# Eight PSUM banks dealt out anew in the attention stage: three pairs for scores, one bank for outputs, one for projections

### Which function is being tuned?

```
def diff_attention(q, k, v, lam, rel_table):              # first mixer, 4 heads, 2 maps
        s = jnp.einsum('bqhmd,bkhmd->bhmqk', qb, kf) * scale
        s = jnp.where(rel >= 0, s + bias[None, :, None], NEG)
        pm = jax.nn.softmax(s, axis=-1)
        w = pm[:, :, 0] - lam * pm[:, :, 1]
        return jnp.einsum('bhqk,bkhe->bqhe', w.astype(v.dtype), v)
...
def mla_attention(q_nope, q_rope, k_nope, k_rope, v):     # second mixer, 8 heads
        s = (jnp.einsum('bqhd,bkhd->bhqk', qn, kn) + jnp.einsum('bqhr,bkr->bhqk', qr, kr)) * scale
        pm = jax.nn.softmax(jnp.where(rel >= 0, s, NEG), axis=-1)
        return jnp.einsum('bhqk,bkhd->bqhd', pm.astype(v.dtype), v)
...
        y = (gates[:, :, 0] * ((oa * jax.nn.silu(a_z)) @ w_br_a[l])
             + gates[:, :, 1] * ((ob * jax.nn.silu(b_z)) @ w_br_b[l])
             + gates[:, :, 2] * ((oc * jax.nn.silu(c_z)) @ w_br_c[l]))
        x = x + rms_norm(y @ w_out[l], norm_post[l])
        x = x + jax.nn.sigmoid(x @ w_ple_gate[l]) * (p[l] @ w_ple_proj[l])
```

### What was edited?

Jobs of the first two mixers deal their score pieces round three pairs (banks 0-1, 2-3, 4-5), put all outputs in bank 6 and all projection units in bank 7. A unit now waits until the one before it has been emptied (before: the one before that), and the first product of a group of outputs waits until the group before it has been read. VectorE reads a group of outputs after the first reduction of a job (before: after all reductions of a job, in the first mixer one job later). The third mixer keeps pairs 0 and 2 for scores and banks 4 and 5 for outputs; the projection units go to bank 7 there too.

```diff
--- before.py
+++ after.py
@@ -547,7 +547,7 @@
 
     def o_bank(n):
 
-        return 4 + (n % 2 if JOBS[n][0] == "c" else (n // (2 if JOBS[n][0] == "a" else 4)) % 2)
+        return 4 + n % 2 if JOBS[n][0] == "c" else 6
 
     def gate_of(st, hd):
 
@@ -579,12 +579,12 @@
 
     def unit_bank(u):
 
-        return UPOS[u] % 4 if UPOS[u] < 8 else 6 + UPOS[u] % 2
+        return UPOS[u] % 4 if UPOS[u] < 8 else 7
 
     def unit_ahead(u):
 
         pos = UPOS[u]
-        return ALLU[pos - 4] if 4 <= pos < 8 else ALLU[pos - 2] if pos >= 10 else None
+        return ALLU[pos - 4] if 4 <= pos < 8 else ALLU[pos - 1] if pos >= 9 else None
 
     TMPU = [u for u in ALLU if u[0] in ("az", "bz", "cz", "lat", "kv", "bq")]
     TPOS = {u: i for i, u in enumerate(TMPU)}
@@ -595,11 +595,10 @@
             return ("lat", u[1] - 8) if u[1] >= 8 else TMPU[TPOS[("lat", 0)] - 1]
         return TMPU[max(TPOS[u] - 2, TPOS[("lat", 15)])] if TPOS[u] > TPOS[("lat", 15)] else TMPU[TPOS[u] - 2]
 
-    PAIR = {}
-    np_ = 0
+    BANK = {}
     for n_ in range(NJ):
-        PAIR[n_] = 2 * (np_ % 2)
-        np_ += len(pieces(JOBS[n_]))
+        for p_ in range(len(pieces(JOBS[n_]))):
+            BANK[(n_, p_)] = 2 * (n_ % 2) if JOBS[n_][0] == "c" else 2 * (len(BANK) % 3)
 
     BAR = {}
 
@@ -796,17 +795,16 @@
         pair_free = {}
         second_free = {}
         o_free = {}
-        piece_no = [0]
 
         def scores(n, p):
 
             st, hd, s = JOBS[n]
             m, c0, w = pieces(JOBS[n])[p]
-            pair = 2 * (piece_no[0] % 2)
-            piece_no[0] += 1
+            pair = BANK[(n, p)]
             if st == "a" and hd < 2 and m == 1:
                 return
-            for b in ((pair, (pair + 2) % 4) if st == "a" and hd < 2 else (pair,)):
+            both = (pair, BANK[(n, p + 1)]) if st == "a" and hd < 2 else (pair,)
+            for b in both:
                 if b in pair_free:
                     fs, fk = pair_free[b]
                     pe.wait_ge(fs.h, fs.at(*fk))
@@ -834,12 +832,12 @@
                     a = c0 + 512 * half
                     b = min(a + 512, c0 + w)
                     for mp in range(2):
-                        mm = pe.matmul(PS((pair + 2 * mp) % 4 + half)[:, 0:b - a], qr[hd % 2][mp * 64:mp * 64 + 64, i * 128:(i + 1) * 128],
+                        mm = pe.matmul(PS(both[mp] + half)[:, 0:b - a], qr[hd % 2][mp * 64:mp * 64 + 64, i * 128:(i + 1) * 128],
                                        kr[hd % 2][mp * 64:mp * 64 + 64, a:b], start=True, stop=True)
                         if half == last:
                             mm.then_inc(s_S.h, s_S.mark(l, n, p + mp))
                 for mp in range(2):
-                    pair_free[(pair + 2 * mp) % 4] = (s_T, (l, n, p + mp))
+                    pair_free[both[mp]] = (s_T, (l, n, p + mp))
                 return
             p0, K = (m * 64, 64) if st == "a" else (0, 128)
             q = qr[hd % 2][p0:p0 + K, i * 128:(i + 1) * 128]
@@ -859,6 +857,9 @@
 
             st, hd, s = JOBS[n]
             bank = o_bank(n)
+            if st == "c" and bank not in o_free:
+                fs, fk = pair_free[4]
+                pe.wait_ge(fs.h, fs.at(*fk))
             if bank in o_free and (st == "c" or n % (2 if st == "a" else 4) == 0):
                 fs, fk = o_free[bank]
                 pe.wait_ge(fs.h, fs.at(*fk))
@@ -1166,13 +1167,12 @@
                         dve.wait_ge(s_S.h, s_S.at(l, n, half))
                     lo = 128 if 4 * s + i4 == 0 else 1
                     c0 = (i4 % 2) * 256
-                    ins = dve.tensor_tensor_reduce(out=SC[k % 3][:, i4, lo:256], in0=PS(PAIR[n] + half)[:, c0 + lo:c0 + 256], in1=bC[:, hd, lo:256],
+                    ins = dve.tensor_tensor_reduce(out=SC[k % 3][:, i4, lo:256], in0=PS(BANK[(n, 0)] + half)[:, c0 + lo:c0 + 256], in1=bC[:, hd, lo:256],
                                                    scale=1.0, scalar=nsk[:, hd:hd + 1], op0=ALU.add, op1=ALU.min,
                                                    accum_out=mn4[:, k % 3, i4:i4 + 1])
                     if i4 % 2 == 1:
                         ins.then_inc(s_T.h, s_T.mark(l, n, half))
                 return
-            pair = PAIR[n]
             todo = reductions(JOBS[n])
             came = [0, 0]
             before = [None, None]
@@ -1196,7 +1196,7 @@
                     dve.wait_ge(s_T.h, s_T.at(*before[m]))
                 key = (l, n, p) if ends else (l, n, p, "far")
                 out = SB[s_slots(n)[m]][:, a:b]
-                ps = PSP((pair + 2 * p) % 4)[:, a - c0:b - c0]
+                ps = PSP(BANK[(n, p)])[:, a - c0:b - c0]
                 if near:
                     ins = dve.tensor_tensor_reduce(out=out, in0=ps, in1=bA[:, hd, 256 - (b - a):256], scale=1.0, scalar=start,
                                                    op0=ALU.add, op1=ALU.min, accum_out=min_col(n, m, came[m]))
@@ -1210,6 +1210,15 @@
                 ins.then_inc(s_T.h, s_T.mark(*key))
                 came[m] += 1
                 before[m] = key
+                if r == 0:
+                    outputs(n)
+
+        def outputs(n):
+            for j in DUE.get(n - 1, []):
+                if JOBS[j][0] == "a" and j % 2 == 1:
+                    merge(j)
+                if JOBS[j][0] == "b" and j % 4 == 3:
+                    b_scale(j)
 
         def merge(n):
 
@@ -1257,7 +1266,7 @@
             q4 = s // 4
             side = side_of(st, hd)
             z, z0 = gate_of(st, hd)
-            bank = 4 + (n // 4) % 2
+            bank = 6
             dve.wait_ge(s_V.h, s_V.at(l, n))
             if q4 == 0 and hd % 4 == 0:
                 dve.wait_ge(s_post.h, s_post.at(l, (st + "z", hd // 4, 7)))
@@ -1297,14 +1306,11 @@
                 dve.wait_ge(s_nw.h, s_nw.n)
                 dve.tensor_scalar(out=stat[:, 40:41], in0=stat[:, 40:41], scalar1=-lam_init(l), scalar2=None, op0=ALU.add).then_inc(s_nw.h, s_nw.mark())
                 dve.wait_ge(s_nw.h, s_nw.n)
-            for j in DUE.get(n - 2, []):
-                if JOBS[j][0] == "a" and j % 2 == 1:
-                    merge(j)
+            if n >= NA + NB:
+                outputs(n)
             for j in DUE.get(n - 1, []):
                 if JOBS[j][0] == "c":
                     c_scale(j)
-                if JOBS[j][0] == "b" and j % 4 == 3:
-                    b_scale(j)
 
             if n <= NJ and ("lat", 15) in units_before(n):
                 dve.wait_ge(s_st.h, s_st.at(l, 15))
```

### What did one profiled run look like?

How to read it: one execution, slowest core, us unless ns; L and a number is a source line. 1 busy time by engine, 2 the same in 40 slices (tenths; PEclk the granted TensorE clock), 3 DMA queues, 4 the chain that set the end, 5 groups by cost and what they waited for, 6 DMA issues and landing times.

```text
span 2470.8 us, 48759 instructions; the slowest of 8 cores (2452.6 to 2470.8 us)
## 1 busy us (share of the span) xinstructions
PE 1990.1 (81%) x13882; PEld 1061.2 (43%) x13882; DVE 1386.9 (56%) x3629; ACT 1313.5 (53%) x2434; POOL 1077.3 (44%) x1700
## 2 busy tenths in 40 slices
PE   2677887777778699998778878786776977999897
PEld 1344544444554344443334444443534633444343
DVE  3257776688757622224554586667787574222265
ACT  3367776677766522223435677666777663222243
POOL 4143635533343345544551664353414433555343
PEclk9899997899988699999899999788999977999999
DMA  9959868689999936635957897777989896566155
GB/s 234 136 86 141 144 130 154 111 153 157 155 127 156 174 37 77 77 37 140 187 145 91 116 146 122 140 143 133 146 163 147 125 176 102 56 73 82 60 142 149
DMA packets 942573, 313.20 MB, mean 127 GB/s; under 512 B 896572, under 2 KB 925288, under 8 KB 941928
## 3 DMA queue, kind: packets, MB, share of 16 engines
q1 hardware_dynamic: 795872, 258.29, 55.9%
q0 software_dynamic: 144288, 49.16, 19.2%
q10 hardware_dynamic: 2152, 2.64, 0.5%
HBM read 139.97 MB, written 26.23 MB: 67 GB/s over the span
## 4 chain that ended last, share of the span: by engine, by line
PE 46%; issue 12%; DVE 11%; SPq 8%; DMA 8%; POOL 6%; ACT 5%; POOLq 2%; DVEq 1%; ACTq 0%
PE ps L648 14%; DMA arena<-arena 8%; PE ps L655 7%; SPq L1786 6%; PE ps L732 4%; PE ps L694 3%; PE ps L667 3%; DVE arena L1208 3%; PE ps L745 3%; PE ps L851 3%; DVE arena L1205 3%; PE ps L738 2%; PE ps L877 2%; ACT arena L1007 1%; POOLq L610 1%
## 5 line engine op out<-in xcount | busy, mean ns | idle before, releaser
L1205 DVE TENSOR_SCALAR_CACHE_REDUCE arena<-ps,arena 128x1024 f32<-128x1024 f32 (+7 forms) x384 | 374.8, 991 | 165.6 <-PE ps L853 73.5
L851 PE MATMUL ps<-arena 128*128 128x512 bf16 (+1 forms) x960 | 279.3, 375 | 149.2 <-DVE arena L1205 79.8
L648 PE MATMUL ps<-arena 128*128 128x512 bf16 x1536 | 366.1, 382 | 14.7 <-SPq L610 14.7
L1013 ACT ACTIVATE arena<-arena 128x1152 bf16<-128x1152 f32 (+15 forms) x256 | 301.8, 1198 | 128.6 <-DMA arena<-arena 68.6
L1007 ACT ACTIVATE arena<-arena 128x1152 bf16<-128x1152 f32 (+15 forms) x256 | 305.7, 1198 | 101.0 <-DVE arena L1201 82.1
L1389 DVE SCALAR_TENSOR_TENSOR arena<-arena,ps 128x512 f32<-128x512 f32 x192 | 132.0, 687 | 385.4 <-ACT arena L1077 383.3
L1077 ACT ACTIVATE arena<-ps 128x512 f32<-128x512 f32 x192 | 114.6, 597 | 412.1 <-PE ps L655 412.1
L1208 DVE TENSOR_SCALAR_CACHE_REDUCE arena<-ps 128x1024 f32<-128x1024 f32 (+1 forms) x224 | 207.4, 953 | 98.0 <-PE ps L837 61.5
L648 PEld LDWEIGHTS ps<-arena 128*128 128x128 bf16 x1536 | 150.8, 98 | 197.6 <-issue 18.3
L732 PE MATMUL ps<-arena 128*128 128x512 bf16 x832 | 213.1, 406 | 22.5 <-DMA arena<-arena 11.2
L1541 POOL TENSOR_TENSOR arena<-arena 128x512 f32<-128x512 f32 x96 | 122.0, 1271 | 231.3 <-ACT arena L946 230.8
(11 more groups left out here) (187 smaller groups left out, 3493.3 us busy)
## 6 DMA issues: line engine op xcount, KB each, us to landing
arena<-w_in POOLq DMA_DIRECT2D x68, 256.0 KB, 5.9
arena<-x SPq DMA_DIRECT2D x32, 512.0 KB, 10.6
arena<-arena SPq DMA_TRANSPOSE x700, 3.8
x_scr<-arena SPq DMA_DIRECT2D x16, 512.0 KB, 3.4
arena<-x_scr SPq DMA_DIRECT2D x16, 512.0 KB, 5.2
out<-arena SPq DMA_DIRECT2D x16, 512.0 KB, 3.5
u_scr<-arena SPq DMA_DIRECT2D x14, 512.0 KB, 3.2
arena<-u_scr SPq DMA_DIRECT2D x14, 512.0 KB, 8.1
```

The lines of the kernel that those rows point to most:

```text
L648: pe.matmul(PS(pg), WG[wb][:, kc, br, :], hT[:, kc, tb * 512:(tb + 1) * 512], start=kc == 0, stop=kc == 7)
L851: mm = pe.matmul(ps[:, 0:b - a], q, kr[hd % 2][p0:p0 + K, a:b], start=True, stop=True)
L1013: act.activation(out=PB[slot4(n)][:, 0:N], in_=SB[s_slots(n)[0]][:, 0:N], func=AF.Exp, scale=-1.0, bias=last_min(n, 0)).then_inc(s_P.h, s_ ...
L1205: ins = dve.tensor_scalar(out=out, in0=ps, scalar1=rsl[:, i:i + 1], scalar2=start, op0=ALU.mult, op1=ALU.min, accum_out=min_col(n, m, came ...
```

### What were the times without the change?

| | before |
|---|---|
| time, median of 3 (us) | 2476.91 (2464.62 to 2671.38) |
| profiled execution (us) | 2473.04, span of its slowest core 2470.8 |
| spans of the 8 cores (us) | 2452.6 to 2470.8 |
| TensorE matmul busy | 1990.1 us, 81% |
| VectorE busy | 1386.9 us, 56% |
| ScalarE busy | 1313.5 us, 53% |
| GpSimd busy | 1077.3 us, 44% |
| mean granted TensorE clock of that core | 0.915 |

### Did it help?

Run time went up by 9.8%.

The changed kernel took 2720.31 us (median of 4, 2713.31 to 2723.37) against 2476.46 us: the ratio is 1.0983, with a 95% interval of 1.0956 to 1.101. It is slower by about 243 us. Some executions ran with a lower clock on a part of the cores; ratios leave them out, and for the one experiment without a ratio I use its two undisturbed times, 2760.96 and 2767.25 us.

The account below looks back on a forecast made before the run. It took a loop of waits, TensorE writing score pieces and VectorE emptying them, to pace the first two mixers, with no engine full. 2477 - 60 (third pair) + 48 (single projection bank) = 2465 us, range 2400 to 2545.

Parts of the forecast that it names:

- What bounds the stage: First two mixers: no engine is full; a loop paces them, TensorE writing a score piece, VectorE emptying it, TensorE writing again.
- The third pair wins 60 us: Scores of the first two mixers: TensorE runs ahead, winning back half of 58.4 us, some 30 us a layer, 60 in all.
- The single projection bank costs 48 us: Projection units behind ScalarE's exponentials: about 20 stalls a layer of 1.2 us net, 24 us a layer, 48 in all.
- The single output bank adds little: Outputs of the first two mixers: one bank costs little, since its reading moves forward behind the first reduction; no size given.
- The strongest way to the other side: Most of roughly 210 units a layer wait on exponentials: 2633 us, halved about 2555; slower by over 2% had chance 0.25.

### Why was the prediction wrong?

The prediction was 2465 us, no change, from two terms: 60 us won by a third pair of score banks and 48 us lost by a single projection bank; the single output bank stood at nothing. The change cost 243 us. The main cause is the single projection bank: with it alone, pairs and output banks left as they were, the kernel took 2709.38 us against 2474.34, a ratio of 1.0956 where the whole change had 1.0983.

- **What bounds the stage: right in part.** It said that no engine is full and that a loop of waits sets the pace: TensorE writes scores, VectorE empties them, TensorE writes again. VectorE's busy time is 1386.9 us before and 1388.4 after, ScalarE's 1313.5 and 1323.1, while the time rose by 243 us, so waits set the pace. But the loop that set it after the change was another, between TensorE's projection units and ScalarE.
- **The third pair wins 60 us: nearly right.** With two pairs in place of three and the rest of the change kept, the kernel took 2761 to 2767 us against 2720, so the third pair is worth some 45 us. TensorE's waits for VectorE before scores fell from 181 us in the kernel before to 32 us, but not by the third pair alone: with both single banks and two pairs they were 116 us. So the third pair removed 84 us of waits and won some 45, about the half that the prediction counted. The waits themselves it had too low, 58.4 us a layer against 91, since it read one line of the scores only.
- **The single projection bank costs 48 us: the step that failed.** The stall was read rightly from the trace: a unit lies finished in its bank until ScalarE is through with the exponentials, the next unit waits, and the next scores behind it. It was counted in 20 places a layer at 1.2 us net, on the ground that it binds only where a job has two units and that ScalarE is usually in time elsewhere. That ground failed, and with it the count. The changed kernel has 232 waits before units in its two layers, 116 a layer, and 311.9 us in total (before: 52 waits, 53.8 us). That is 1.3 us a wait, near the 1.2 counted; the whole term measured 236 us in place of 48. By the kernel's own list a layer has 212 units, 0 to 4 a job, and in the first two mixers only 62 of them follow another unit of the same job, so crowding can't make 116 waits. A stall needs none: even where ScalarE had been idle, a unit of two activations came back only 1.4 us after its end (in the trace of the run told next a unit ended at 180.55, was emptied from 180.70 to 181.79, and the next began at 181.93 us). When ScalarE was made to empty all units of a job before that job's exponentials, the single bank still cost 163 of its 236 us (2633.82 us), so that about a third of the loss comes from ScalarE's order. In that run about 167 of the 231 us of waits lay in the emptying and the hand-over themselves and 65 us before ScalarE had begun. How much of the 163 us comes from the exponentials, which that order holds back, was not separated.
- **The single output bank adds little: wrong.** One output bank together with the earlier read of the outputs cost 90 us (2562.46 us), of which the earlier read alone cost 40 (2515.21 us). The read puts 1.1 us (second mixer) to 1.5 us (first mixer) of VectorE's work ahead of the remaining reductions of a job; with it alone TensorE's waits for VectorE before scores rose from 181 to 213 us, and none arose before products. The single bank adds the other 50 us: with it the first product of a group waits for the read, 122.5 us of such waits with two pairs and 105 us in the changed kernel, against 5 before.
- **The strongest way to the other side, that most units wait: near in count and size.** It had 120 stalls a layer and 216 us for the single projection bank, against 116 waits a layer and 236 us measured. It came to 2633 us, was then halved to 2555 us, and the range ended at 2545. At full size it was still 87 us short, mainly by the output bank and the earlier read, which it left out too. Nothing in the profile spoke for halving it: that every unit now hangs on the emptying of the one before it could be read from the edit. Its reason, the exponentials ahead of the emptying, was only a part, as said above.

The measured parts: projection bank 236 us, output bank and earlier read 90 us, both together 290 us, since they overlap, and the third pair wins back some 45 us of these. That this comes to the 243 us is no check, as the 45 us are the distance of the run without the third pair from the changed kernel. Eight banks don't hold three score pairs, two projection banks and an output bank, so what the third pair is worth without the single projection bank stays open.

The Trainium skill, page "Perfetto Trace Analysis", section "Matmuls", says that independent matmul groups should rotate through different PSUM banks, so that the emptying of one overlaps the matmuls of the next. The runs agree: units that rotate over two banks wait 53.8 us for ScalarE in all, units with one bank, in the kernel with that change alone, 319.9 us.

### What carries over to other kernels?

Give the second buffer of a pair away only after counting every hand-over that it hides: multiply the number of uses by the whole time from the end of writing to the next permission to write, the consumer's place in its own order included. That is an upper bound, as the producer has other work to do in between. A producer that works in order stalls at its narrowest buffer, and free buffers for the work behind it help only a little: here a third pair won some 45 us of 290. When a wait shrinks at one line, look for it at the other lines of the same engine before calling it a gain.

### What did the runs show of the hardware?

With the waits came a lower granted clock of TensorE. The granted clock and the busy time (us from the start; matmul, weight load, VectorE, ScalarE, GpSimd busy, clock, DMA share) around the 4.17 us wait of the changed kernel:

```profile
262.00:267.80 5.80, 1.67 (x15) 0.89 (x12) 4.58 (x15) 5.70 (x18) 0.00 (x0) 1.00 1.30 185
267.80:271.20 3.40, 3.36 (x20) 1.94 (x20) 0.00 (x0) 0.46 (x1) 3.00 (x3) 0.64 1.50 203
```

and around the same job before the change:

```profile
240.00:243.20 3.20, 2.57 (x26) 1.96 (x26) 2.43 (x13) 2.97 (x3) 1.04 (x2) 1.00 0.55 50
243.20:246.00 2.80, 2.52 (x21) 1.62 (x20) 2.59 (x8) 2.80 (x12) 0.00 (x0) 1.00 1.45 196
```

After a stretch in which TensorE was busy for 1.67 of 5.80 us the clock was 0.64, a mixture of the two levels 1.2 and 2.4 GHz, and the unit took 2.75 us; before the change it was 1.00 there and such a unit took 1.92 us. Over the span TensorE's busy time grew from 1990.1 to 2048.9 us for the same 13882 matmuls, some 59 us of slower work; with the single projection bank alone it was 2051.1 us. How much of the 243 us this makes was not measured, as TensorE's busy time is not all on the path that sets the pace. The Trainium skill, page "TensorE: Matmul & The Clock Gate", section "A second HAM failure mode: psum-queue depth-cycling", describes a kernel whose short idle times between matmul groups, as it cycles through PSUM banks, make the clock fall and rise again. The trace agrees in kind: 1.00 and then 0.64 in the rows above, and a mean granted clock of 0.915 before and 0.883 after.
